# Decoder layer on eight cores: projection stages interleaved, the next tile's normalised transpose moved into the gates

### What does this kernel compute?

```python
def hybrid_layer(x, mem, ...):                    # x: (8, 8192, 1024)
    h = rms_norm(x, g_mix)
    proj = jnp.einsum('bsd,dc->bsc', h, w_in)     # 1024 -> 6144
    q_sb, k_sb, v_sb, x_lru, y_lru, q_x, gate_logits = jnp.split(proj, splits, axis=-1)
    q_sb, k_sb = rms_norm(q_sb, g_q_sb), rms_norm(k_sb, g_k_sb)      # 8 heads of 64
    o_sb = stick_breaking_attention(q_sb, k_sb, v_sb)
    o_lru = rglru_branch(x_lru, y_lru, ...)       # conv, gates, scan, times gelu(y)
    o_x = memory_cross_attention(q_x, mem, ...)   # 4 heads of 128, 256 memory tokens
    u = jnp.einsum('bsnc,ncd->bsnd', jnp.stack([o_sb, o_lru, o_x], axis=2), w_branch)
    gates = jax.nn.sigmoid(gate_logits.reshape(B, S, 3, 1024))
    x = x + jnp.einsum('bsd,de->bse', jnp.sum(gates * u, axis=2), w_out)
    return x + hierarchical_moe(rms_norm(x, g_ffn), ...)   # 4 groups of 8 SwiGLU experts
```

### What does the change do?

The query items of the memory attention are cut into four stages and the q/k items into two; v stays whole. Three items are active at a time, and the program takes one stage of each in turn. The front of the next tile is emitted after gate 9 of the present one (the first tile's ahead of the loop). All arithmetic and all buffers stay as they were; only the order of the instructions in each queue differs.

```diff
--- before.py
+++ after.py
@@ -264,9 +264,12 @@
             SX.op("act", lambda e: e.activation(out=sstile.t[:, col:col + 1], in_=sstile.t[:, col:col + 1], func=AF.Exp, scale=-0.5),
                   reads=[sstile], writes=[sstile])
 
-        def feat_norm(P, ncols, onesmat, nfeat, gcol, out_tt, out16):
+        def feat_norm_a(P, ncols):
             sq = wk16.next()
             SX.op("act", lambda e: e.activation(out=sq.t[:, 0:ncols], in_=P.t[:, 0:ncols], func=AF.Square), reads=[P], writes=[sq])
+            return sq
+
+        def feat_norm_b(P, sq, ncols, onesmat, nfeat, gcol, out_tt, out16):
             A = PA.next()
             SX.op("pe", lambda e: e.matmul(A.t[:, 0:ncols], onesmat, sq.t[:, 0:ncols], start=True, stop=True), reads=[cst, sq], writes=[A])
             ln = wk32.next()
@@ -275,6 +278,12 @@
             SX.op("act", lambda e: e.activation(out=r.t[:, 0:ncols], in_=ln.t[:, 0:ncols], func=AF.Exp, scale=-0.5), reads=[ln], writes=[r])
             SX.op("dve", lambda e: e.scalar_tensor_tensor(out=out16, in0=P.t[:, 0:ncols], scalar=sc.t[:, gcol:gcol + 1], in1=r.t[:, 0:ncols],
                                                          op0=ALU.mult, op1=ALU.mult), reads=[P, sc, r], writes=[out_tt])
+
+        def feat_norm(P, ncols, onesmat, nfeat, gcol, out_tt, out16):
+            sq = feat_norm_a(P, ncols)
+            feat_norm_b(P, sq, ncols, onesmat, nfeat, gcol, out_tt, out16)
+        feat_norm.a = feat_norm_a
+        feat_norm.b = feat_norm_b
         return rms_rstd, feat_norm
 
     with ExitStack() as stO:
@@ -415,11 +424,18 @@
                 return P
 
             def p1_qk(ci, hTt, c0):
-                P = proj_fm(ci, hTt)
-                o = ob16.next()
-                feat_norm(P, 512, ones64, 64, 0 if ci < 4 else 1, o, o.t[:])
-                dst = (qT_d if ci < 4 else kT_d)[(ci % 4) * 128:(ci % 4 + 1) * 128, c0:c0 + 512]
-                S1.dma("sp", dst, o.t[:], reads=[o])
+                L = {}
+
+                def a():
+                    L["P"] = proj_fm(ci, hTt)
+                    L["sq"] = feat_norm.a(L["P"], 512)
+
+                def b():
+                    o = ob16.next()
+                    feat_norm.b(L["P"], L["sq"], 512, ones64, 64, 0 if ci < 4 else 1, o, o.t[:])
+                    dst = (qT_d if ci < 4 else kT_d)[(ci % 4) * 128:(ci % 4 + 1) * 128, c0:c0 + 512]
+                    S1.dma("sp", dst, o.t[:], reads=[o])
+                return [a, b]
 
             def p1_v(blk, hTt, c0):
                 P = PM.next()
@@ -431,33 +447,48 @@
                 S1.dma("sp", v_d[c0 + blk * 128:c0 + (blk + 1) * 128, :], o.t[:], reads=[o])
 
             def p1_qx(h, hTt, c0):
-                P = proj_fm(20 + h, hTt)
-                qn = wk16.next()
-                feat_norm(P, 512, ones128, 128, 2, qn, qn.t[:])
-                pms = []
-
-                def sx(mb):
-                    Sx = PM.next()
-                    S1.op("pe", lambda e: e.matmul(Sx.t[:], kmem.t[:, h, mb * 128:(mb + 1) * 128], qn.t[:], start=True, stop=True),
-                          reads=[kmem, qn], writes=[Sx])
-                    pm = wk16.next()
-                    S1.op("act", lambda e: e.activation(out=pm.t[:], in_=Sx.t[:], func=AF.Exp), reads=[Sx], writes=[pm])
-                    pms.append(pm)
-                for mb in range(2):
-                    sx(mb)
-                Ox = PM.next()
-                Dn = PA.next()
-                for mb in range(2):
-                    S1.op("pe", lambda e, mb=mb: e.matmul(Ox.t[:], vmem.t[:, mb, h * 128:(h + 1) * 128], pms[mb].t[:], start=(mb == 0), stop=(mb == 1)),
-                          reads=[vmem, pms[mb]], writes=[Ox])
-                for mb in range(2):
-                    S1.op("pe", lambda e, mb=mb: e.matmul(Dn.t[:], ones128, pms[mb].t[:], start=(mb == 0), stop=(mb == 1)),
-                          reads=[cst, pms[mb]], writes=[Dn])
-                rd = wk32.next()
-                S1.op("dve", lambda e: e.reciprocal(out=rd.t[:], in_=Dn.t[:]), reads=[Dn], writes=[rd])
-                o = ob16.next()
-                S1.op("dve", lambda e: e.tensor_tensor(out=o.t[:], in0=Ox.t[:], in1=rd.t[:], op=ALU.mult), reads=[Ox, rd], writes=[o])
-                S1.dma("sp", oxT_d[h * 128:(h + 1) * 128, c0:c0 + 512], o.t[:], reads=[o])
+                L = {}
+
+                def a():
+                    L["P"] = proj_fm(20 + h, hTt)
+                    L["sq"] = feat_norm.a(L["P"], 512)
+
+                def a2():
+                    qn = wk16.next()
+                    L["qn"] = qn
+                    feat_norm.b(L["P"], L["sq"], 512, ones128, 128, 2, qn, qn.t[:])
+
+                def b():
+                    qn = L["qn"]
+                    pms = []
+
+                    def sx(mb):
+                        Sx = PM.next()
+                        S1.op("pe", lambda e: e.matmul(Sx.t[:], kmem.t[:, h, mb * 128:(mb + 1) * 128], qn.t[:], start=True, stop=True),
+                              reads=[kmem, qn], writes=[Sx])
+                        pm = wk16.next()
+                        S1.op("act", lambda e: e.activation(out=pm.t[:], in_=Sx.t[:], func=AF.Exp), reads=[Sx], writes=[pm])
+                        pms.append(pm)
+                    for mb in range(2):
+                        sx(mb)
+                    L["pms"] = pms
+
+                def c():
+                    pms = L["pms"]
+                    Ox = PM.next()
+                    Dn = PA.next()
+                    for mb in range(2):
+                        S1.op("pe", lambda e, mb=mb: e.matmul(Ox.t[:], vmem.t[:, mb, h * 128:(h + 1) * 128], pms[mb].t[:], start=(mb == 0), stop=(mb == 1)),
+                              reads=[vmem, pms[mb]], writes=[Ox])
+                    for mb in range(2):
+                        S1.op("pe", lambda e, mb=mb: e.matmul(Dn.t[:], ones128, pms[mb].t[:], start=(mb == 0), stop=(mb == 1)),
+                              reads=[cst, pms[mb]], writes=[Dn])
+                    rd = wk32.next()
+                    S1.op("dve", lambda e: e.reciprocal(out=rd.t[:], in_=Dn.t[:]), reads=[Dn], writes=[rd])
+                    o = ob16.next()
+                    S1.op("dve", lambda e: e.tensor_tensor(out=o.t[:], in0=Ox.t[:], in1=rd.t[:], op=ALU.mult), reads=[Ox, rd], writes=[o])
+                    S1.dma("sp", oxT_d[h * 128:(h + 1) * 128, c0:c0 + 512], o.t[:], reads=[o])
+                return [a, a2, b, c]
 
             def p1_gate(j, hTt, c0):
                 P = proj_fm(24 + j, hTt)
@@ -534,24 +565,39 @@
                     S1.dma("sp", olruT_d[c * 128:(c + 1) * 128, c0:c0 + 512], o.t[:], reads=[o])
                 return [s0, s1, s2, s3, s4, s5]
 
-            for it in range(NT):
-                c0 = it * 512
+            def p1_front(it):
                 hTt = hT.next()
                 sst = sspool.next()
                 for blk in range(4):
                     p1_xblk(it, blk, hTt, sst)
-                for ci in range(8):
-                    p1_qk(ci, hTt, c0)
-                for blk in range(4):
-                    p1_v(blk, hTt, c0)
-                for h in range(4):
-                    p1_qx(h, hTt, c0)
+                return hTt
+
+            hT_next = p1_front(0)
+            for it in range(NT):
+                c0 = it * 512
+                hTt = hT_next
+                items = []
+                for i4 in range(4):
+                    items.append(p1_qx(i4, hTt, c0))
+                    items.append(p1_qk(2 * i4, hTt, c0))
+                    items.append(p1_qk(2 * i4 + 1, hTt, c0))
+                    items.append([lambda blk=i4: p1_v(blk, hTt, c0)])
+                active = []
+                while items or active:
+                    while items and len(active) < 3:
+                        active.append(items.pop(0))
+                    for itm in list(active):
+                        itm.pop(0)()
+                        if not itm:
+                            active.remove(itm)
                 stages = []
                 for j in range(24):
                     if j % 6 == 0:
                         stages = lru_stages(j // 6, hTt, c0)
                     p1_gate(j, hTt, c0)
                     stages[j % 6]()
+                    if j == 9 and it + 1 < NT:
+                        hT_next = p1_front(it + 1)
             S1.finalize()
 
     if 2 in PH:
```

### Where does the old version spend its time?

The page is one execution under the profiler, slowest core; times in us unless marked ns, Lnnn a source line. Parts: engine busy times, 40 slices in busy tenths (PEclk is TensorE's granted clock), DMA queues, the critical chain, the costliest instruction groups (busy, mean ns, idle before and its releaser), DMA issues. The chain is left out here.

```text
span 16692.3 us, 223956 instructions; the slowest of 8 cores (16534.1 to 16692.3 us)
## 1 busy us (share of the span) xinstructions
PE 12286.7 (74%) x68719; PEld 6556.5 (39%) x69764; DVE 5823.8 (35%) x8782; ACT 9097.9 (55%) x10812; POOL 4993.8 (30%) x2874
## 2 busy tenths in 40 slices
PE   5777775666666666666666666799979979997997
PEld 2222222222222222222222233477657757775775
DVE  2333332100000000000000355566656656665665
ACT  4555565999999999999999311222212212221221
POOL 0000000777777777777777422100000000000000
PEclk7777787999999999999999888899989989998998
DMA  3111112000000000000000344322232232223222
GB/s 75 49 43 51 43 52 76 9 5 4 4 3 3 3 3 2 3 3 2 2 3 2 95 121 123 115 73 77 65 109 77 77 102 71 77 76 101 74 77 79
DMA packets 643127, 845.67 MB, mean 51 GB/s; under 512 B 89904, under 2 KB 556976, under 8 KB 641456
## 3 DMA queue, kind: packets, MB, share of 16 engines
q1 hardware_dynamic: 635200, 810.57, 15.5%
q0 software_dynamic: 6768, 20.71, 0.7%
HBM read 666.11 MB, written 185.60 MB: 51 GB/s over the span
## 5 line engine op out<-in xcount | busy, mean ns | idle before, releaser
L645 POOL TENSOR_TENSOR sb_rs<-sb_rs,sb_sp 128x1024 bf16<-128x1024 bf16 (+2 forms) x2112 | 4298.5, 2035 | 1689.0 <-ACT sb_sp L627 1627.2
L957 DVE SCALAR_TENSOR_TENSOR sb_acc<-ps_PD,sb_cmb,sb_acc 128x512 f32<-128x512 f32 x4096 | 3066.3, 749 | 342.7 <-PE ps_PG L938 6.4
L941 ACT ACTIVATE sb_sg<-ps_PG 128x512 f32<-128x512 f32 x1024 | 611.4, 597 | 4555.4 <-PE ps_PU L938 4309.1
L639 PE MATMUL ps_PP<-sb_sp,sb_cst 128*128 128x512 bf16 (+3 forms) x4029 | 1501.1, 376 | 2128.1 <-ACT sb_sp L627 1965.5
L627 ACT ACTIVATE sb_sp<-sb_ue 128x1024 bf16<-128x1024 f32 (+1 forms) x2176 | 2216.1, 1018 | 323.0 <-ACT sb_ue L621 10.7
L654 DVE TENSOR_TENSOR sb_ww<-sb_ww,sb_cst 128x256 bf16<-128x256 bf16 x256 | 217.8, 851 | 5917.3 <-ACT sb_ww L652 5917.3
L938 PE MATMUL ps_PG<-sb_h2T,sb_wg 128*128 128x256 bf16 x16384 | 1964.4, 273 | 389.9 <-DMA sb_cmb<-comb 389.9
L621 ACT ACTIVATE sb_ue<-ps_PP 128x1024 f32<-128x1024 f32 (+1 forms) x2176 | 2130.4, 979 | 46.3 <-PE ps_PP L614 42.9
L652 ACT ACTIVATE sb_ww<-ps_PP 128x1024 bf16<-128x1024 f32 (+1 forms) x2176 | 2108.4, 969 | 14.9 <-PE ps_PP L642 13.8
L954 PE MATMUL ps_PD<-sb_wd,sb_at 128*128 128x512 bf16 x7680 | 1883.3, 379 | 138.8 <-DVE sb_acc L957 111.4
L938 PE MATMUL ps_PU<-sb_h2T,sb_wu 128*128 128x256 bf16 x16384 | 1957.0, 273 | 0.0
(11 more groups left out here) (260 smaller groups left out, 8287.0 us busy)
## 6 DMA issues: line engine op xcount, KB each, us to landing
sb_sgs<-w_gate SPq DMA_DIRECT2D x1024, 128.0 KB, 2.4
sb_sus<-w_up SPq DMA_DIRECT2D x1024, 128.0 KB, 2.8
sb_sds<-w_down SPq DMA_DIRECT2D x256, 512.0 KB, 4.9
gT<-sb_ob SPq DMA_DIRECT2D x384, 128.0 KB, 1.7
sb_gt<-gT SPq DMA_DIRECT2D x384, 128.0 KB, 3.1
sb_xt<-x SPq DMA_DIRECT2D x64, 512.0 KB, 4.8
sb_x_0<-x SPq DMA_DIRECT2D x54, 512.0 KB, 4.3
sb_x_1<-x SPq DMA_DIRECT2D x53, 512.0 KB, 4.3
```

Source lines behind the costliest of these rows:

```text
L639: S2.op("pe", lambda e, hh=hh: e.matmul(P.t[:, hh * 512 + lo:(hh + 1) * 512], negLI, sp.t[:, hh, lo:512], start=False, stop=first, skip_gr ...
L645: S2.op("pool", lambda e: e.tensor_tensor(out=rsn.t[:, :, lo:512], in0=rs.t[:, :, lo:512], in1=sp.t[:, :, lo:512], op=ALU.add), reads=[rs, ...
L957: S4.op("dve", lambda e: e.scalar_tensor_tensor(out=acc.t[:, gb, half * 512:(half + 1) * 512], in0=Pd.t[:], scalar=cmb.t[:, gb, ex:ex + 1] ...
```

### How fast was the old version?

| | us |
|---|---|
| time, median of 6 runs | 16585.87 |
| lowest to highest | 16576.81 to 16679.46 |
| profiled execution, its own time | 16694.17 |
| its span, slowest core (4) | 16692.3 |
| spans of the other cores | 16534.1 to 16669.9 |
| TensorE busy, whole span | 12286.7 (74%) |
| ScalarE busy | 9097.9 (55%) |
| VectorE busy | 5823.8 (35%) |
| GpSimd busy | 4993.8 (30%) |

### What was expected?

The prediction took phase 1 as bound by TensorE's in-order queue and its waits for ScalarE and VectorE. Savings of 10.4 and 3.8 us, 14.2 us times 15.5 tiles, took 220 us off 16,586: 16,366 us, between 16,220 and 16,490.

### Faster or slower?

The kernel now needs 1.6% less time.

| | before | after |
|---|---|---|
| time, median us | 16609.82 (16 runs) | 16384.49 (8 runs) |
| lowest to highest, us | 16576.81 to 16730.47 | 16301.72 to 16428.38 |
| profiled execution, us | 16694.17 | 16383.85 |

The ratio of the new kernel to the old is 0.9841, with a 95% interval of 0.9808 to 0.9874: faster by 1.6%, about 264 us of the 16,586 us before; the two medians of the table lie 225 us apart, and the two lowest times 275 us. Forecast were 16,366 us: 220 us less, a ratio of 0.987.

A forecast was written before the change was run, and what follows sets the result against it.

The forecast's parts named there:

- interleaving term: Phase 1 projections with norms and memory attention: interleaving three items cuts 69.4 us to about 59, 10.4 us saved a tile.
- The step that failed: Projections and memory attention: 164 matmuls at 0.272 us each take 44.6 of 69.4 us; the rest is TensorE waiting.
- The row for the pace: Profile row of the gate stretch: 264 matmuls in 71.90 us, 0.272 us each, at granted clock 0.80.
- The base of 69.4 us: Projections with norms and memory attention in a tile before the change: 22.90 + 7.90 + 38.60 us for 164 matmuls.
- The queue reasoning: Interleaved half tile: stalls of 3.4, 2.6, 1.2 and 0.2 us remain, the 3.36 us reciprocal standing ahead of the next normalisation.
- The front's term: Front moved behind gate 9: about 5 us saved, less 1.3 us for a table load, leaving 3.8 us a tile.
- The rival that didn't come: Denser TensorE granted clock 0.68, not 0.80: a tile's 428 matmuls cost 20 us more, about 16,680 us; slower: chance 0.03.

### Why was the prediction right, and which term was too small?

**The outcome and its main cause.** The kernel became faster by 1.6% (ratio 0.9841, interval 0.9808 to 0.9874; median 16,384 us, inside the forecast 16,220 to 16,490), all of it in phase 1, where the projections' stretch fell from 2575.8 to 2298.7 us on cores at full pace. The main cause is the interleaving of q/k, v and memory attention items: alone it saves 220.6 of these 277.1 us. And more than half of what it saves is not waiting. On core 3 the phase became 217.9 us shorter with it: TensorE's busy time, for the same matmuls, fell by 139.5 us (1813.1 to 1673.6), its waits by 78.4 us. The 139.5 us are not all pace: the last matmul before a wait counts 0.16 us more, and there are 132 fewer waits. That leaves some 118 us of lost pace won back, by estimate. The granted clock over the phase rose from 0.84 to 0.89.

**That TensorE's pace was lost to the short waits is shown directly.** With 80 useless matmuls a tile put into the old kernel's waits, and every other engine's chain as it was, phase 1 became 146.4 us shorter on cores at full pace, and eight projections behind a head's scores took 1.89 us in place of 2.4 to 3.4. Full pace is 0.216 us for a matmul of 512 columns, the 2.4 GHz level; 0.43 us is the 1.2 GHz level, at which the eight first projections behind the old front ran (3.57 us). In the old memory attention TensorE stood for 0.8, 2.5 and 0.7 us in every head of 9.7 us, and its groups of eight took 2.4 to 3.4 us, between the 1.89 us of full pace and 3.57. The Trainium skill (TensorE: Matmul & The Clock Gate, Part 1: The HAM clock gate) says that the throttled state is the default and activity releases it; the run with the useless matmuls agrees.

**The prediction's interleaving term, 10.4 us of a tile, was too small, and right for a reason that holds only in part.** It measured 13.8 (220.6 us over 16 tiles). The step that failed was to price the matmuls at 0.272 us, the pace of the gates at a granted clock of 0.80, before and after alike, and to book all the rest as waiting. So the prediction had waits of 24.8 us in a tile fall to 14.8 (10.0 us by its own terms). On core 3 TensorE's waits for the other engines in this part of the tiles were 353.5 us, 22.1 a tile, and fell to 272.4, 17.0 a tile, with the interleaving alone. About 5 us a tile came from the waits, then, half of what was forecast; 8.7 us came from the busy time, which was forecast to stay (some 7.4 of it pace, by the estimate above). That the sum came near is in part luck: one half of the term was too large and the other was put at nothing.

The row for the pace came from core 4, whose clock was held down through most of phase 1: it stood at 0.81 from 1077 to 1113 us, where core 0's gates ran at 1.00 once they were under way. The clock of the interleaved part was what the change moved. The Trainium skill (the same page and part) describes a limiter that takes a whole die to 13/16, 0.81, of the clock. The 0.81 agrees with it; the whole die does not always: with the useless matmuls in, cores 2 and 3 had 0.77 over the middle of phase 1, and cores 0 and 1 of the same die 0.91. A reading of another core would have shown the difference ahead of the change: the spans of the two dies lay about 108 us apart. The base of 69.4 us was also read short, as its window starts 5.0 us behind the first projection of the tile (990.50 us); the whole part took 74.4 us there.

**The queue reasoning named the right instruction.** The prediction followed the queues and found waits of 3.4, 2.6, 1.2 and 0.2 us in half a tile. The trace shows, in the second half of a tile, 3.0 (0.98, 1.20 and 0.78 in a row), 3.06, 1.44 and 1.46 us, 8.9 in place of 7.4, and 10.4 in the first half; it missed that the projections after the output wait for a PSUM buffer too. It named VectorE's reciprocal ahead of the next item's normalisation as the reason: with a copy of 0.69 us in its place, the waits of 3.05 and 1.46 us fell to 0.8 and nothing, and phase 1 lost another 134.3 us. The wait of 1.45 us stayed, so that one is ScalarE's.

**The front's term, 3.8 us of a tile, was right in size.** The prediction said that the front is moved and not spread out, and that only ScalarE's wait for x and the last hT copy go, less a table load that comes back. Moved alone it saved 51.9 us on cores at full pace, 3.5 us of each of 15 tiles; the four cores read lie within 25 us of each other, so the size is rough. Its stretch fell from 26 to 20 us, and the table load of 1.28 us did come back: with the whole change TensorE waits 2.41 us at the first Ln of a tile, with the interleaving alone 0.98. The Trainium skill (ScalarE activation tables: per-element evaluation and per-set limits, What a function is on this engine) gives 1283 ns for such a load; the trace agrees.

**The two parts add up.** 220.6 and 51.9 us make 272.5 of 277.1. On core 3 TensorE was busy for 1693.1 us with both and for 1673.6 with the interleaving alone, and waited for 601.2 and 675.0 us: moving the front saves waits and gives a little of the pace back. Of the whole change's 272.2 us there, 120.0 are busy time and 152.2 waits.

**The rival that didn't come.** The strongest way to slower was a denser TensorE that is granted less clock. In phase 1 the clock rose, from 0.83 to 0.88 on core 0 over some 2,000 us. What holds the clock of some cores down at times was not tried here; it is there in the kernel before and in the kernel after, and stays open.

### What carries over to other kernels?

When a stretch of matmuls is broken by waits of a microsecond or two, read the length of the matmuls behind the waits as well as the waits: here a little more of the interleaving's gain was pace than waiting. Interleaving independent items pays through both, as far as the in-order queues of the other engines allow, and one slow instruction in such a queue (a reciprocal of 3.36 us) sets what is left. Before a pace goes into a sum, read it on all cores. And start a window at the first instruction of its part: the prediction's base was read 5.0 us short, as much as the interleaving saved in waits in a tile.

### What did the runs show of the hardware that was not expected?

Matmuls that nobody needs made phase 1 faster on cores at full pace: 80 of them a tile took 146.4 us off 2575.8 us, because the needed ones ran in 0.22 us and no longer in 0.3 to 0.43. On cores whose clock was held down they took off only some 20 of 2,678 us. And waits alone don't tell the clock: a wait of 3.05 us between runs of nearly unbroken matmuls left the next eight at 1.89 us, while 2.5 us in each head of 9 to 10 us left them at 2.4 to 3.4, and waits of 2.41, 1.20 and 0.83 us with three matmuls between them left them at 3.51.

The clock can be held down on one pair of cores and not on its neighbours: 0.77 on cores 2 and 3 and 0.91 on cores 0 and 1, in one execution, phase 1 taking 2658 and 2429 us.
